# Query tiles of an attention branch moved between the transposes, states and outputs of a linear-attention branch, with the index products read ahead of its norm

## What was changed

On TensorE the query tiles 2 and 3 come first, then the transposes, query tile 0, the states, query tile 1, and the outputs. The first index product follows the outputs directly, the second follows key tile 0 and two norm sums, and the third follows key tile 1; the other two norm sums come behind it. The index products have four banks of their own meanwhile. ScalarE reads the query tiles in the new order. VectorE reads all three index products as soon as the outputs are there, ahead of `gla_out`, with another scratch tile; the search for the largest of tile 1 then runs in one go. The two weight pieces of the queries change places in the stream.

```diff
@@ -665,15 +665,16 @@
             for m in range(4):
                 linear("gr", [m], KD, hhi, hlo, 0, "gla_r")
                 level(4 + m)
-            share_banks(main=[6, 7])
-            linear("dq", range(2), KD, hhi, hlo, 0, "dq_read")
-            share_banks(main=[0, 1, 2, 3, 4, 5])
+            share_banks(main=[6, 7, 0, 1, 2, 3, 4, 5])
+            linear("dq", range(2, 4), KD, hhi, hlo, 0, "dq_read")
             pe.wait_ge(sem("khat"), 1)
             for c in range(ST - 1):
                 o = open_bank(("khat", c), "ktok")
                 for a in range(2):
                     ins = pe.transpose(o[:, a * P:(a + 1) * P], ksc[:, a, c * P:(c + 1) * P], ident)
                 mark(ins, ("khat", c))
+            linear("dq", [0], KD, hhi, hlo, 0, "dq_read")
+            share_banks(main=[4, 5, 6, 7, 0, 1, 2])
             for c in range(ST - 1):
                 pe.wait_ge(sem("ktok"), c + 1)
                 o = open_bank(("upd", c), "state")
@@ -683,6 +684,8 @@
                     ins = pe.matmul(o[r, c0:c0 + P], ktok[:, c, c0 + 64 * (h % 2):c0 + 64 * (h % 2) + 64],
                                     vg[:, c, h * P:(h + 1) * P], start=True, stop=True)
                 mark(ins, ("upd", c))
+            linear("dq", [1], KD, hhi, hlo, 0, "dq_read")
+            share_banks(main=[0, 1, 2, 4])
             pe.wait_ge(sem("state"), 3)
             pe.wait_ge(sem("level_read"), 4 * LEVELS)
             for h in range(4):
@@ -701,28 +704,27 @@
             def index_products(T):
                 for h in range(4):
                     r = slice(64 * (h % 2), 64 * (h % 2) + 64)
-                    o = open_bank(("idx", T, h), "index_read")
+                    o = open_bank(("idx", T, h), "index_read", "side")
                     mark(pe.matmul(o[:, 0:(T + 1) * P], iq[r, h // 2, T * P:(T + 1) * P], ik[r, 0:(T + 1) * P],
                                    start=True, stop=True), ("idx", T, h))
 
-            linear("dq", range(2, 4), KD, hhi, hlo, 0, "dq_read")
+            share_banks(side=[0, 1, 2, 4])
+            index_products(1)
+            share_banks(main=[5, 6, 3])
+            linear("dk", [0], KD, hhi, hlo, 0, "dk_read")
             for h in range(2):
                 norm_sum(("sum_og", h), 1)
-            share_banks(main=[6, 7])
-            linear("dk", [0], KD, hhi, hlo, 0, "dk_read")
-            share_banks(main=[0, 1, 2, 3, 4, 5])
+            index_products(2)
+            share_banks(main=[7, 6, 3])
+            linear("dk", [1], KD, hhi, hlo, 0, "dk_read")
+            index_products(3)
             for h in range(2, 4):
                 norm_sum(("sum_og", h), 1)
-            share_banks(main=[7, 6])
-            linear("dk", [1], KD, hhi, hlo, 0, "dk_read")
-            share_banks(main=[2, 3, 4, 5, 0, 1])
-            index_products(1)
+            share_banks(main=[0, 1, 2, 4, 6, 3])
             linear("dk", [2], KD, hhi, hlo, 0, "dk_read")
-            index_products(2)
             linear("dk", [3], KD, hhi, hlo, 0, "dk_read")
-            index_products(3)
-            share_banks(main=[0, 1, 2, 3, 4, 5])
             linear_tokens("dv", 512, hhi, hlo, "dv_read")
+            share_banks(main=[5, 0, 1, 2, 3, 4], side=[])
 
             def qk_norms(h):
                 norm_sum(("sum_dq", h), 1)
@@ -1379,16 +1381,17 @@
             act.wait_ge(sem("khat"), 1)
             for c in range(ST - 1):
                 evacuate(("khat", c), ktok[:, c, :], "ktok", w=256)
+            for m in (2, 3):
+                evacuate(("dq", m), dq[:, m, :], "dq_read")
             for h in range(4):
                 evacuate(("og", h), og[:, h, :], "og_read")
             finished(act, ("og", 3))
             act.wait_ge(sem("og_read"), 4)
             squares_of(2, lambda k: og[:, k, :])
+            for m in range(2):
+                evacuate(("dq", m), dq[:, m, :], "dq_read")
+            squares_of(2, lambda k: og[:, 2 + k, :])
             for a in range(2):
-                for m in (2 * a, 2 * a + 1):
-                    evacuate(("dq", m), dq[:, m, :], "dq_read")
-                if a == 0:
-                    squares_of(2, lambda k: og[:, 2 + k, :])
                 for h in (2 * a, 2 * a + 1):
                     rstd_of(("sum_og", h), P, slot=h % 2)
                     hi_of("yb", h, ahi[:, 4 + h, :])
@@ -1948,6 +1951,22 @@
                                                    bank(("upd", c), 256)[:, a_], op0=ALU.mult, op1=ALU.add),
                             "state" if a else "step")
 
+            def index(T):
+                w = (T + 1) * P
+                sc = selmask[T]
+                for h in range(4):
+                    finished(dve, ("idx", T, h))
+                    dst = sc if h == 0 else work[:, 0:w]
+                    run(V.tensor_scalar(dst, bank(("idx", T, h), w), 0.0, iwt[:, T, h:h + 1], ALU.max, ALU.mult),
+                        "index_read")
+                    if h:
+                        run(V.tensor_tensor(sc, sc, work[:, 0:w], ALU.add))
+                run(V.tensor_tensor(sc[:, T * P:w], sc[:, T * P:w], noadm, ALU.add))
+
+            finished(dve, ("og", 3))
+            for T in (1, 2, 3):
+                index(T)
+
             def gla_out(h, dst):
                 wait_rstd()
                 run(V.scalar_tensor_tensor(dst, og[:, h, :], col("gla_g"), rstds[h % 2], op0=ALU.mult, op1=ALU.mult),
@@ -1956,19 +1975,6 @@
                 run(V.tensor_tensor(dst, dst, rg[:, h, :], ALU.mult), "unsplit")
 
             split("yb", 4, gla_out, ahi, alo, 4)
-
-
-            def index(T):
-                w = (T + 1) * P
-                sc = selmask[T]
-                for h in range(4):
-                    finished(dve, ("idx", T, h))
-                    dst = sc if h == 0 else eqm[:, 0:w]
-                    run(V.tensor_scalar(dst, bank(("idx", T, h), w), 0.0, iwt[:, T, h:h + 1], ALU.max, ALU.mult),
-                        "index_read")
-                    if h:
-                        run(V.tensor_tensor(sc, sc, eqm[:, 0:w], ALU.add))
-                run(V.tensor_tensor(sc[:, T * P:w], sc[:, T * P:w], noadm, ALU.add))
 
             def qk_normed(h):
                 for t, g, r_ in ((dq, "qn", rstds[0]), (dk, "kn", rstds[1])):
@@ -2000,11 +2006,7 @@
 
 
             rounds = TOPK // 8
-            index(1)
-            index(2)
-            largest(1, range(8))
-            index(3)
-            largest(1, range(8, rounds))
+            largest(1, range(rounds))
             select(1)
             mod_sum(10)
             largest(2, range(8))
@@ -2665,7 +2667,8 @@
         parts[f"mod{n}"] = [moving_rows(z["w_mod"][:, n * 512:(n + 1) * 512])]
     parts["av"], parts["au"] = [moving_rows(a_v)], [moving_tiles(a_u)]
     parts["gr"] = [moving_tiles(gr)]
-    parts["dq"], parts["dk"], parts["dv"] = [moving_tiles(dq)], [moving_tiles(dk)], [moving_rows(dv)]
+    heads = moving_tiles(dq)
+    parts["dq"], parts["dk"], parts["dv"] = [heads[PIECE:], heads[:PIECE]], [moving_tiles(dk)], [moving_rows(dv)]
     for name, w in (("gqk", moving_tiles(np.concatenate([gq, gk], 1))), ("misc", moving_tiles(misc)),
                     ("gv", moving_rows(gv))):
         parts[name + "0"], parts[name + "1"] = [w[:PIECE]], [w[PIECE:]]
```

## The program it belongs to

```python
def gla_scan(q, k, v, g):
    ...
    def step(state, inp):
        qc, kc, vc, gc = inp
        b = jnp.cumsum(gc, axis=2)
        b_last = b[:, :, -1:, :]
        o_inter = jnp.einsum('bhtd,bhde->bhte', qc * jnp.exp(b), state)
        ...
        o = o_inter + jnp.einsum('bhts,bhse->bhte', attn, vc)
        new_state = (jnp.exp(b_last[:, :, 0, :])[..., None] * state
                     + jnp.einsum('bhsd,bhse->bhde', kc * jnp.exp(b_last - b), vc))
        return new_state, o
...
    o_b = rms_norm(o_b, gla_norm_g) * jax.nn.silu(g_r.reshape(bsz, s, GLA_HEADS, GLA_DV))
    q = rms_norm(d_q.reshape(bsz, s, DSA_HEADS, DSA_HDIM), dsa_qnorm_g)
    k = rms_norm(d_k.reshape(bsz, s, DSA_HEADS, DSA_HDIM), dsa_knorm_g)
...
        raw = jnp.einsum('bthd,bsd->bths', iqb, ik)
        score = jnp.einsum('bths,bth->bts', jax.nn.relu(raw), iwb).astype(jnp.float32)
        admissible = key_pos[None, :] <= qpos[:, None]
        score = jnp.where(admissible[None], score, -jnp.inf)
        _, top_idx = lax.top_k(score, topk)
```

## The kernel as it stood

| what | before |
|---|---|
| median of the runs | 1830.27 us |
| profiled execution, its own time | 1828.94 us |
| span of the profiled execution | 1827.1 us |
| TensorE busy, whole span | 1658.9 us (91%) |
| VectorE busy, whole span | 927.3 us (51%) |
| two query tiles, 48 matmuls, 282.98 to 294.03 | 11.05 us |
| states, 24 matmuls | 1.53 us |
| outputs, first matmul to the last one's end, 297.76 to 315.14 | 17.38 us |
| two norm sums | 1.88 us |
| first of seven later steps of the sum for mod10, up to the last | 9.04 us |
| the same for mod11 | 5.48 us |
| TensorE's wait ahead of the outputs, ended by VectorE at 297.76 | 1.28 us |
| TensorE's wait in the second merge, ended by ScalarE at 432.76 | 4.12 us |

### Its profile

How to read it: one execution, slowest core, us unless ns; L and a number is a source line. 1 busy time by engine, 2 the same in 40 slices (tenths; PEclk the granted TensorE clock), 3 DMA queues, 4 the chain that set the end, 5 groups by cost and what they waited for, 6 DMA issues and landing times. The chain is left out here.

```text
span 1827.1 us, 20751 instructions
## 1 busy us (share of the span) xinstructions
PE 1658.9 (91%) x7768; PEld 1305.4 (71%) x7768; DVE 927.3 (51%) x1446; ACT 490.9 (27%) x929; POOL 1001.2 (55%) x945
## 2 busy tenths in 40 slices
PE   4999999889889879999997989999798799999995
PEld 2778887666767657778886777666575588888884
DVE  7784652598763262234455823775455633132234
ACT  2211432223141121124443512433444420010011
POOL 2757753546617336758971455131373187677771
PEclk9999997989999979999999999999898899999997
DMA  9455421132212043334543642101121022222221
GB/s 359 150 191 200 149 72 67 58 141 91 92 47 93 1 143 116 121 108 170 185 159 142 230 127 70 47 24 47 46 93 69 24 92 94 105 101 93 92 70 46
DMA packets 32695, 197.55 MB, mean 108 GB/s; under 512 B 3735, under 2 KB 7591, under 8 KB 10964
## 3 DMA queue, kind: packets, MB, share of 16 engines
q1 hardware_dynamic: 26040, 179.57, 27.3%
q10 hardware_dynamic: 5836, 14.03, 2.3%
q0 software_dynamic: 720, 2.62, 0.4%
HBM read 190.90 MB, written 7.66 MB: 109 GB/s over the span
## 5 line engine op out<-in xcount | busy, mean ns | idle before, releaser
L2556 POOL TENSOR_TENSOR b_wlo<-b_raw,b_whi 128x512 fp32r<-128x512 f32 x516 | 697.3, 1358 | 70.0 <-ACT b_whi L1541 34.5
L2550 POOL TENSOR_SCALAR b_whi<-b_raw 128x512 fp32r<-128x512 f32 x420 | 309.4, 737 | 720.2 <-PE ps L444 539.2
L442 PE MATMUL ps<-b_hhi,b_whi 128*128 128x512 f32 (+1 forms) x1112 | 448.9, 404 | 25.7 <-POOL b_wlo L2556 9.4
L443 PE MATMUL ps<-b_hlo,b_whi 128*128 128x512 f32 (+1 forms) x1112 | 439.7, 395 | 0.0
L444 PE MATMUL ps<-b_hhi,b_wlo 128*128 128x512 f32 (+1 forms) x1112 | 439.4, 395 | 0.0
L442 PEld LDWEIGHTS ps<-b_hhi,b_whi 128*128 128x128 f32 x1112 | 213.8, 192 | 89.1 <-issue 37.7
L444 PEld LDWEIGHTS ps<-b_hhi,b_wlo 128*128 128x128 f32 x1112 | 213.6, 192 | 45.7
L443 PEld LDWEIGHTS ps<-b_hlo,b_whi 128*128 128x128 f32 x1112 | 214.0, 192 | 43.6 <-issue 1.2
L442 PE MATMUL ps<-b_ahi,b_whi 128*128 128x512 f32 x432 | 177.8, 411 | 10.9 <-DVE b_alo L1747 4.2
L444 PE MATMUL ps<-b_ahi,b_wlo 128*128 128x512 f32 x432 | 171.7, 397 | 0.0
L443 PE MATMUL ps<-b_alo,b_whi 128*128 128x512 f32 x432 | 171.6, 397 | 0.0
(11 more groups left out here) (345 smaller groups left out, 2101.0 us busy)
## 6 DMA issues: line engine op xcount, KB each, us to landing
b_raw<-in_stream SPq DMA_DIRECT2D x165, 1024.0 KB, 4.8
bias_near<-bias_vectors ACTq DMA_DIRECT2D x1, 2298.0 KB
b_x<-in_xT SPq DMA_DIRECT2D x1, 2048.0 KB, 13.2
b_x<-in_xT ACTq DMA_DIRECT2D x1, 2048.0 KB, 8.0
h_tokens<-b_y ACTq DMA_DIRECT2D x1, 2048.0 KB, 11.7
b_arena<-in_cw ACTq DMA_DIRECT2D x1, 2048.0 KB, 7.3
out<-b_x SPq DMA_DIRECT2D x8, 256.0 KB, 2.0
bias_compressed<-bias_vectors ACTq DMA_DIRECT2D x1, 1024.0 KB
```

What stands on the lines that cost most here:

```text
L442: pe.matmul(o, ahi_, bhi_, start=start, stop=False)
L443: pe.matmul(o, ahi_, blo_, start=False, stop=False)
L2550: nc.gpsimd.tensor_scalar(whi[:, s, c], raw[:, r, c], 1.0, 1.0, ALU.mult, ALU.mult)\
L2556: nc.gpsimd.tensor_tensor(wlo[:, s, c], raw[:, r, c], whi[:, s, c].bitcast(F32), ALU.subtract)\
```

## Timing with the edit

Run time stayed within half a per cent, down by 0.43%.

The change makes the kernel slightly faster: a median of 1820.45 us against 1829.8 us, 20 runs each, which is a ratio of 0.9957 with a 95% interval of 0.9941 to 0.9973. The profiled execution took 1820.01 us with a span of 1818.2 us.

What follows compares the result with a forecast made beforehand. The prediction took VectorE's chain from gla_out to mod_sum(11) as the bound. Starting the norm 3.5 us earlier plus some 1.5 us in the first mod sum, with new TensorE waits swallowing the rest, gave 1825 us, range 1813 to 1835.

Steps and rivals of the forecast that it cites:

- The 11 us wait: TensorE's value product waits 11 us for PSUM banks of unread index products; removal plus moved reading suggested 15 us, less expected.
- The two new waits: TensorE waits about 7 us at the fourth norm sum and longer for mod_sum(11), swallowing the rest of the gain.
- the clock of the outputs: Outputs on TensorE, 17.4 us before at clock 0.51, about 10 at full clock; taken as 14 with query tiles between.
- From the norm to the second mod sum: VectorE's chain from gla_out to mod_sum(11): norm starts 3.5 us earlier, plus some 1.5 us in the first mod10 sum.
- the forecast's terms: TensorE from the transposes' end at 294.9 through query tiles, states, key tiles, sums and outputs; third index product near 337.5.
- The 1.5 us of the mod sums: The first mod10 sum on VectorE, stretched to 9 us, gets its weights earlier and saves some 1.5 us.
- The chain that it called unbroken: VectorE runs without a break from gla_out to mod_sum(11), so the gain is only what VectorE gains.

## Looking back

### Why the prediction was right in direction and range, and where its terms were off

The forecast was 1825 us, 5 us faster, with a range of 1813 to 1835; measured were 1820.45 us, 9.35 us faster in the medians, and some 8 us by the ratio of 0.9957 (0.9941 to 0.9973).

**The 11 us wait was no gain of 11 us: right.** The forecast said that TensorE's wait for index reading would go, and that VectorE's chain from the norm to the second mod sum would keep what it freed. The second mod sum is VectorE's sum of modulation vectors for mod11, the first that for mod10. Before, TensorE waited four times for 16.9 us in all between the last level product and the first attention logits; after, twice for 16.6 us (in a second trace of each, 16.4 and 18.4 us). With a key tile moved ahead of the third and fourth norm sum, the new 8.88 us wait fell to 3.34 us, the wait for the second mod sum rose from 7.67 to 12.36 us, and the kernel took 1819.18 us, 0.9965 of before (0.9944 to 0.9987), against 0.9957 for the change.

**The two new waits: right, and the first a little small.** Forecast were about 7 us at the fourth norm sum, measured 8.88; the longer wait for the second mod sum came as said. The fourth sum needs a bank that ScalarE reads only after the first head's norm, and the norm now stands behind all three index reads.

**The main cause is the clock of the outputs, and the forecast took it as a half measure.** It put the outputs at 14 us, between 17.4 as before, mostly at half clock, and about 10 at the full one; they took 10.85 us. That term was 3.2 us too large, and what it measured lies near one of the two levels, not between them. In the kernel before TensorE made transposes and states, thin products, and waited 1.28 us; some 2.5 us into the outputs the granted clock fell to 0.5 (1.2 GHz) and came back only after them, near 320 us. With query tiles between it stays at 1.00 (2.4 GHz). That this is the cause is shown by taking it away: the change with all query tiles ahead of the transposes has outputs of 17.08 us at clock 0.5 to 0.56, reads ahead as the change does, has no 11 us wait, and took 1.0007 of the time before (0.9979 to 1.0035). Conversely the kernel before with a single query tile moved between states and outputs, and nothing read ahead, has outputs of 10.85 us and took 0.9969 (0.9942 to 0.9995). There the norm started 10.3 us earlier, which is 6.5 us of the outputs, the 1.28 us wait, and about 2.5 us on the matmuls behind the outputs that had still run at half clock. The section "What's actually happening" of the Trainium skill's page "TensorE: Matmul & The Clock Gate" says that the gate passes fewer clock pulses or all of them by how busy the engine has been of late; the granted clock of 1.00 behind a full-width tile agrees with it, while through the 20 us at 0.5 the records show TensorE busy, so that busy time as the trace counts it doesn't tell the two cases apart.

**From the norm to the second mod sum: several errors that met.** Forecast was a gain of 3.5 us for VectorE at the start of the norm, and 1.5 us more because the first mod sum would get its weights earlier, 5 us in all up to the second mod sum. The third index product came 334.91 - 295.73 = 39.2 us after the transposes, where the forecast's terms gave 42.6, as the outputs were shorter. But the norm started 343.10 - 334.91 = 8.2 us behind it instead of 6.2. The reading began 1.2 us behind the product rather than 0.6 and took 6.95 us rather than 5.6; its last full-width addition took 1.55 us, and one like it 0.69. So the norm gained 4.9 us, not 3.5. The 1.5 us of the mod sums did not come: the seven steps of the first took 7.77 us instead of 9.04, but those of the second took 6.91 instead of 5.48, 14.7 us together against 14.5. (In a second trace of the kernel before, the first took 7.75 us with nothing changed.) What came instead the forecast had put at nothing: the norm of all four heads took 17.65 us before and 14.39 us in the change. The chain that it called unbroken has gaps there, in which VectorE waits for ScalarE, 5.5 us before and 4.6 us after; in the kernel before ScalarE also copied two query tiles between the second and the third head (1.06 us). Why the rest got shorter was not tested. The search and selection of tile 1 then took 20.1 us instead of 18.7. The second mod sum ended 123.3 us after the last level product, against 129.1 before: 5.8 us gained, 5 forecast. That these are so close is luck.

**The missed term: what comes behind the second mod sum.** The forecast let the gain end there and carried it on unchanged. Between that and the first attention logits another 2.9 us were gained (8.7 in all). About 1.5 us of it lie in VectorE's selection of tile 2, as the norms behind it started 7.3 us earlier though the sum ended 5.8 us earlier; the rest lies in the second merge, where TensorE's wait of 4.12 us went away and its matmuls behind the 7.67 us wait ran at half clock. This part goes with reading ahead and not with the clock. From the end of the second mod sum to the first logits it took 84.8 to 86.9 us in the four traces of kernels that read ahead, the one with outputs at half clock among them, and the wait was between 0 and 0.96 us. It took 88.0 to 89.4 us in the five traces of kernels that read late, and the wait was 4.12 us each time. That the wait's going is what gained the time is not shown: with one query tile moved and nothing read ahead it stayed, and the whole stretch was 207.2 us all the same. That 4.12 us stood in the table of before, and the forecast did not ask what would become of it.

**What stays open.** With the query tiles interleaved alone, and the index products read late as before, two sets of runs gave 1.0002 (0.9980 to 1.0024) and 0.9974 (0.9950 to 0.9999), while two traces show the changed stretch 6.4 us and more shorter. With the outputs at half clock no gain in time was measured. What reading ahead adds on top of the interleaving is small in the traces: with the same order of query tiles it ended the second mod sum 0.6 us later (123.3 against 122.7) and the stretch 0.6 to 2.3 us earlier. The times say up to 7 us, most of which lies outside the changed stretch in the traces; that was not settled. Nor is it needed for a gain: the one query tile moved, with nothing read ahead, gave the shortest stretch, 207.2 us against 208.4 and 210.1 in two traces of the change.

### What to carry to other kernels

Look for stretches of thin matmuls with a short wait and see whether the granted clock fell behind them: one tile of full-width work that is due anyway, put in between, can be worth more than the removal of the largest wait. Here one moved tile did about as much as the whole change (0.9969 and 0.9957). Before a wait is taken as a gain, see which engine ends the next one; if that engine's own chain doesn't get shorter, the wait only moves. When a kernel's executions differ by more than the effect, compare the traces over the stretch that was changed, from one event to another that all versions have, and let the times say whether the rest stayed the same.

### What the runs showed of the hardware that was not expected

- Behind thin products and a wait of 1.28 us the granted clock of the kernel before was 0.5 for 20 us (300 to 320 us), and TensorE's records show it busy all that time. The same outputs behind 24 matmuls of 128x512 kept 1.00. Whether the wait or the thin products did it was not separated, as the wait went with the tile put in between.
- An addition of two SBUF tensors on VectorE took 1.52 us while GpSimd was making its split, and 0.56 us in the kernel after, where GpSimd was idle. The other traces repeat it: 1.52 us beside the split in all five of kernels that read the index products late, 0.56 us without it in all four that read them ahead. The timeline of VectorE and that of GpSimd before, then VectorE's timeline and a window of all engines after:

```profile
422.66 1.52 DVE L1998 TENSOR_TENSOR b_arena<-b_arena,b_x 128x384 f32<-128x384 f32 x1
```

```profile
422.31 1.46 POOL L2556 TENSOR_TENSOR b_wlo<-b_raw,b_whi 128x512 fp32r<-128x512 f32 x1
```

```profile
417.50 0.56 DVE L2004 TENSOR_TENSOR b_arena<-b_arena,b_x 128x384 f32<-128x384 f32 x1
```

```profile
413.00:419.00 6.00, 6.00 (x28) 4.98 (x27) 5.58 (x13) 0.00 (x0) 0.00 (x0) 1.00 0.09 40
```

  The Trainium skill's page "GPSIMD Engine Reference", section "Specifications", says that GpSimd shares its SBUF interfaces with VectorE and contends with instructions that have two SBUF inputs; these rows agree.
- The granted clock differs between executions of one kernel in places that nothing touched: from 1100 to 1200 us it was 0.97 in the first trace of the change and 1.00 in the second, and the rest of the program behind the changed stretch took 1818.2 - 489.51 = 1328.7 and 1321.2 us.
